# A two-layer hybrid decoder: expert queries made token-major, two heads at a time, and spread over more ticks

## The chip, the cores and the metric

The kernel runs on one core of a Trainium2 chip. Its engines are TensorE (PE; its weight loads are shown apart as PEld), VectorE (DVE), ScalarE (ACT), GpSimd (POOL) and SyncE (SP), each with its own in-order instruction stream; semaphores tie them together. Sixteen DMA engines move data between HBM and the on-chip memory SBUF; matmul results land in PSUM. The metric is the device time of one execution in microseconds, lower is better.

## The reference

The input x is 256 tokens by 1024, fp32. Each of two layers does:

```
h = rms_norm(x, norm1_g)
proj = h @ w_in                      # 1024 x 7184: q, k, v of four branches, 4 merge gates
o_fox, o_lru, o_dil, o_nsa = forgetting attention, recurrent branch,
                             dilated attention, compressed/selected/window attention
merged = sum_b sigmoid(gate_b) * (o_b @ w_br_b);  x += merged @ w_out
h2 = rms_norm(x, norm2_g)
# PEER: 8 heads; each head's query has two halves of 128
q = (h2 @ peer_w_q).reshape(tokens, 8, 2, 128)
# scores of each half against 128 sub-keys, top 16 of each, top 16 of the 256 sums,
# softmax over them; expert e is one row of peer_u and one of peer_v (16384 x 1024 each)
x += sum_e softmax_e * gelu(h2 . peer_u[e]) * peer_v[e]      # 16 experts per head and token
```

and a final RMSNorm follows. The change concerns the query product `h2 @ peer_w_q` (1024 x 2048).

## The kernel before

Tokens are cut into two blocks of 128, so there are four *steps* s (layer s // 2, block s % 2). A step has a *mixer* (everything up to h2 and the queries) and an *expert phase* of 8 *units*, one per head, each with 16 experts. For expert number n of a unit GpSimd gathers 128 rows of 4 KB from `peer_u` (one per token, 512 KB), VectorE takes the dot product of each row with h2 (`dot`, L1568), and GpSimd gathers the matching rows of `peer_v`. A weighted row is added either by TensorE (`weigh`, L856: a diagonal matrix times the row, two halves of 512 columns) or by VectorE (L1594). All rows pass through a ring of 12 tiles (`rows`), so a gather waits until the row 12 places before is used. GpSimd issues u-rows 6 ahead of v-rows.

All engines are written out by one clock of *ticks*: a loop over `tick` on each engine emits what is due at that tick. A tick has no duration; it only sets the order of instructions within an engine's stream. A unit is 32 ticks (one dot every second tick), a step 256. The mixer of step s is a set of generators (`Lane`s) with base `first_tick(s)`, which is 256 x (s - 1): the mixer of step s is interleaved with the experts of step s - 1. Step 0's mixer has nothing beside it. Step 1's base is moved 10 ticks earlier (`EARLY`). `lower_ticks` gives the ticks within a mixer: small projections 21 to 68, gates and branches 70 to 171, output projection 177 to 184, and the queries at 193 to 208 (heads 0 to 3) and 242 to 257 (heads 4 to 7), four matmuls a tick.

A head's query is made transposed (query dimension on the partitions): stationary is a 128 x 128 tile of `peer_w_q`, moving is h2 transposed (`hT`, 128 columns), eight k-steps for each of two halves (L834), into one of two PSUM tiles `pmm`. ScalarE copies the 256 columns to `qT` (L1111), and `pmm_act` counts it. TensorE multiplies it with the sub-keys (`key_scores`, L844), VectorE finds the top 16 (`top`, L1502 on), and GpSimd takes the indices (L1189). Key scores of unit g + 2 are due at tick 16 of unit g; those of units 0 and 1 at `FIRST` and `SECOND`, right after head 0 and head 1.

Weights come through a ring of five slots (`wring`) in loads of 1 MB on SyncE's queue. A load waits until the slot's last user is done (`used_up`): for most chunks that is counted after each pair of k-steps (`w_used`), but for the query weights it is the end of head 3 for the first four loads and of head 7 for the other four. A query load holds 2 k-tiles by 1024 columns (runs of 4 KB in HBM).

`turn` (L558) is four PE transposes of 128 x 128 into the PSUM tile `paux`, which ScalarE empties; `aux_full` and `aux_done` count these uses. `deviation` is ScalarE's Square with a sum and then Sqrt. In the last step ScalarE copies h2 (`hn`) into `pmm`, and from expert row `HP_FROM` on the dots read it there.

## Time and profile before

| | us |
|---|---|
| median of 3 runs | 1939.01 (1936.39 to 1942.72) |
| the profiled execution | 1941.52 |
| its span in the profile | 1939.7 |

The page gives busy times over the span; TensorE's granted clock (PEclk) as a fraction of full speed (0.5 and 1.0 are 1.2 and 2.4 GHz); the rate of DMA in 40 slices of 48.5 us; and the chain of work that ended last. "Share" of DMA is the mean busy share of the 16 DMA engines. In the rows of windows further down the columns are: start and end in us; length; then busy us with the number of instructions in brackets for PE, PEld, DVE, ACT and POOL in this order; PEclk; DMA share; GB/s. In a timeline, instructions of one kind are merged into one line with their count; what stands in square brackets is how long the engine was idle before the first and what released it. An fp32 matmul shows as two records. SPq is SyncE's queue of DMA issues.

### The profile page before, as it was taken

Reading aid. Unit: us, or ns where it says so; the run is one execution under the profiler, and the core shown is the slowest. Engines: PE = TensorE matmul, PEld = TensorE weight load, DVE = VectorE, ACT = ScalarE, POOL = GpSimd, SP = SyncE. Lnnn points to the kernel's source line nnn. Section 1 sums busy time; section 2 is a strip of 40 time slices with the busy share of each in tenths; the row PEclk is TensorE's granted clock in tenths of the full one; section 3 lists DMA queues with packets and bytes.
Section 4 is the critical chain, followed back from the end, with each engine's and each line's share of the span. In section 5 each row is a group of like instructions: output and inputs, shape, how many; then the busy total and the mean of one; then the engine's idle time right before and its main releaser. Section 6 shows DMA issues by size and latency. Waiting matters only on the chain.

```text
span 1939.7 us, 19736 instructions
## 1 busy us (share of the span) xinstructions
PE 1605.5 (83%) x5128; PEld 773.1 (40%) x5128; DVE 1356.5 (70%) x3708; ACT 395.0 (20%) x1214; POOL 1147.4 (59%) x1085
## 2 busy tenths in 40 slices
PE   8998599999786777899888578999988677777776
PEld 3544534454352533444335243444434352222222
DVE  1431477879777776787866767796887687777754
ACT  2421211322120121131212011132212112111111
POOL 2000277556567776565666777664666677777774
PEclk9999899999997889999998889999998898999998
DMA  9656699999999999999999999999999999999997
GB/s 364 239 198 229 270 414 411 408 412 411 407 399 382 391 411 403 403 409 411 411 405 381 407 373 411 410 405 402 393 411 411 396 349 407 400 409 409 409 409 285
DMA packets 211879, 740.24 MB, mean 382 GB/s; under 512 B 21816, under 2 KB 34724, under 8 KB 211768
## 3 DMA queue, kind: packets, MB, share of 16 engines
q0 software_dynamic: 147984, 537.42, 70.2%
q1 hardware_dynamic: 63784, 201.56, 27.0%
q8 instruction: 42, 0.69, 0.1%
q14 instruction: 69, 0.57, 0.1%
HBM read 737.86 MB, written 1.05 MB: 381 GB/s over the span
## 4 chain that ended last, share of the span: by engine, by line
PE 36%; DMA 31%; DVE 13%; issue 11%; POOL 7%; ACT 2%; POOLq 0%; SPq 0%; DVEq 0%; ACTq 0%
DMA rows<-in_peer_v_dram,gidx 27%; PE acc L856 14%; PE pmm L570 11%; POOL rows L1177 7%; PE pmm L834 5%; DVE rows L1568 4%; DMA rows<-in_peer_u_dram,gidx 2%; DVE x L1594 1%; DMA wring<-in_w_in_dram 1%; PE pmm L606 1%; PE psc L630 1%; DMA wring<-in_peer_w_q_dram 1%; PE ppo L654 1%; PE ppo L645 1%; PE paux L558 1%
## 5 line engine op out<-in xcount | busy, mean ns | idle before, releaser
L856 PE MATMUL acc<-rows,diag 128*128 128x512 f32 x1552 | 811.5, 651 | 265.6 <-DMA rows<-in_peer_v_dram,gidx 243.4
L1177 POOL DMA_INDIRECT rows<-in_peer_u_dram,gidx x512 | 549.2, 1073 | 392.7 <-issue 122.2
L1177 POOL DMA_INDIRECT rows<-in_peer_v_dram,gidx x512 | 572.4, 1118 | 191.9 <-issue 134.0
L856 PEld LDWEIGHTS acc<-rows,diag 128*128 128x128 f32 x1552 | 288.4, 202 | 692.6 <-DMA rows<-in_peer_v_dram,gidx 411.2
L1568 DVE CUSTOM_DVE_ANT_0 rows<-rows,hn 128x1024 f32<-128x1024 f32 x388 | 473.5, 1222 | 114.5 <-DMA rows<-in_peer_u_dram,gidx 107.1
L570 PE MATMUL pmm<-wring,hT 128*128 128x512 f32 x1024 | 498.3, 606 | 10.8 <-DMA wring<-in_w_in_dram 6.8
L570 PEld LDWEIGHTS pmm<-wring,hT 128*128 128x128 f32 x1024 | 188.4, 195 | 206.5 <-issue 186.3
L1568 DVE CUSTOM_DVE_ANT_0 rows<-rows,pmm 128x1024 f32<-128x1024 f32 x124 | 151.2, 1220 | 66.5 <-DMA rows<-in_peer_u_dram,gidx 64.6
L1130 ACT ACTIVATE diag<-ident,wv 128x128 f32<-128x128 f32 x388 | 144.4, 393 | 171.3 <-DVE wv L1587 152.2
L1594 DVE SCALAR_TENSOR_TENSOR x<-rows,wv,x 128x1024 f32<-128x1024 f32 x124 | 159.2, 1284 | 20.8 <-DMA rows<-in_peer_v_dram,gidx 20.5
L834 PEld LDWEIGHTS pmm<-hT,wring 128*128 128x128 f32 x1024 | 128.8, 202 | 37.1 <-issue 20.5
L834 PE MATMUL pmm<-hT,wring 128*128 128x128 f32 x1024 | 129.7, 285 | 15.6 <-DMA wring<-in_peer_w_q_dram 14.4
L1189 POOL COPY gidx<-eidx 128x16 uint32<-128x16 uint32 x32 | 14.0, 437 | 189.4 <-DVE eidx L1557 189.2
L1122 ACT ACTIVATE gt<-gin 128x4 f32<-128x4 f32 x128 | 26.1, 204 | 452.6 <-DVE gin L1577 452.6
L948 ACT ACTIVATE proj<-ppo 128x128 f32<-128x128 f32 (+1 forms) x72 | 23.7, 330 | 183.7 <-PE ppo L645 183.4
L1402 DVE TENSOR_REDUCE nmax<-psc 128x1 f32<-128x128 f32 (+1 forms) x72 | 25.6, 355 | 47.1 <-PE psc L630 38.9
L606 PE MATMUL pmm<-wring,oT 128*128 128x512 f32 x112 | 53.4, 612 | 0.0
L1111 ACT ACTIVATE qT<-pmm 128x256 f32<-128x256 f32 x32 | 12.3, 384 | 186.4 <-PE pmm L834 186.4
L654 PEld LDWEIGHTS ppo<-value,proj 128*128 128x128 f32 x216 | 34.9, 192 | 35.4 <-issue 22.3
L630 PE MATMUL psc<-Tk,Tq 64*128 64x128 f32 (+1 forms) x144 | 42.5, 375 | 0.0
L1568 DVE DVE_READ_ACCUMULATOR2_ANT actv<- 128x1 f32 x512 | 42.0, 82 | 0.0
L940 ACT ACTIVATE proj<-psc,nmax 128x128 f32<-128x128 f32 (+1 forms) x72 | 30.2, 420 | 52.6 <-DVE nmax L1402 52.4
(253 smaller groups left out, 1204.6 us busy)
## 6 DMA issues: line engine op xcount, KB each, us to landing
wring<-in_w_in_dram SPq DMA_DIRECT2D x96, 1024.0 KB, 9.6
wring<-in_peer_w_q_dram SPq DMA_DIRECT2D x32, 1024.0 KB, 9.9
wring<-in_w_in_dram SPq DMA_DIRECT2D x16, 1040.0 KB, 9.7
wring<-in_w_out_dram SPq DMA_DIRECT2D x16, 1024.0 KB, 9.2
wring<-in_nsa_w_v_dram SPq DMA_DIRECT2D x8, 1024.0 KB, 31.1
rows<-in_peer_u_dram,gidx POOLq DMA_INDIRECT x512, 11.3
rows<-in_peer_v_dram,gidx POOLq DMA_INDIRECT x512, 11.6
w1k<-in_nsa_w_k_dram SPq DMA_DIRECT2D x2, 2048.0 KB, 22.6
```

The lines of the kernel that those rows point to most:

```text
L570: ins = mmul(pmm[:, half, :], hT[:, k, :], w[:, k % 2, 512 * half:512 * half + 512], start=(k == 0), stop=(k == KC - 1))
L606: ins = mmul(pmm[:, half, :], oT[:, t0 + k, :], w[:, k, 512 * half:512 * half + 512], start=(k == 0), stop=(k == ks - 1))
L630: last = mmul(o, Tq[DH * hq:DH * hq + DH, gq, :], Tk[DH * hk:DH * hk + DH, gk, 0:nk], start=False, stop=not fox, skip_group_check=True)
L654: last = mmul(o, probT[:, i % 2, c * P:(c + 1) * P], value[:, c, vc:vc + DH], start=(c == 0), stop=(c == b))
L834: last = mmul(pmm[:, j % 2, a * P:(a + 1) * P], w[:, k % 2, c:c + P], hT[:, k, :], start=(k == 0), stop=(k == KC - 1))
L856: last = mmul(acc[:, half, :], diag[:, m % NDIAG, :], rows[:, n % ROWS, 512 * half:512 * half + 512], start=first, stop=True, skip_group_c ...
L940: A(prob[:, i % 2, 0:nk], psc[:, i % 2, 0:nk], ACT.Exp, bias=nmax[:, i:i + 1], accum_out=lsum[:, i:i + 1]).then_inc(exp_done, 1)
L1122: A(gt[:, g % 2, c], gin[:, g % 2, c], ACT.Tanh, scale=GELU_S).then_inc(gt2_done, 1)
L1130: A(diag[:, m % NDIAG, :], ident[:, :], ACT.Copy, scale=wv[:, g % 2, k:k + 1]).then_inc(diag_done, 1)
L1177: nc.gpsimd.indirect_dma_start(out=rows[:, n % ROWS, :], out_offset=None, in_=table.rearrange("l e d -> (l e) d"), in_offset=bass.Indirect ...
L1568: V.tensor_tensor_reduce(out=rows[:, r, :], in0=rows[:, r, :], in1=h, scale=1.0, scalar=0.0, op0=ALU.mult, op1=ALU.add, accum_out=actv[:, ...
L1594: STT(x[:, b, :], rows[:, n % ROWS, :], wv[:, g % 2, k:k + 1], x[:, b, :], ALU.mult, ALU.add).then_inc(sums_dve, 1)
```

## The change

- The queries are made token-major, in four *sets* of two heads: stationary is a tile of `hT` (128 tokens), moving are 512 columns of `peer_w_q`, eight matmuls a set. ScalarE copies the set (128 x 512) to `nq` in SBUF, TensorE transposes its four 128 x 128 tiles into `paux` (`turned_queries`), and ScalarE copies them to `qT`. `key_scores` now waits for that copy.
- A query load is 4 k-tiles by 512 columns (runs of 2 KB); its slot is released when its four k-steps are done.
- Ticks: set 0 at 193 to 200 (one matmul a tick), sets 1 to 3 from 205, 225 and 245 at two matmuls in five ticks, the last at 262, which is tick 6 of the next step. The turns are 2 ticks after each set's last matmul (202, 224, 244, 264).
- `EARLY` is gone: step 1's mixer starts on its normal tick. `FIRST` and `SECOND` are three ticks apart, right after turn 0 and behind the first matmul of set 1. `gain1` moves from tick 12 to 13, `HP_FROM` by four rows, and the ScalarE copy of `hn` into `pmm` from tick 3 to tick 11 of the last step.
- The two small gain loads of layer 0 go on ScalarE's DMA queue, at its start.
- ScalarE does a Sqrt of a constant at tick 2 after the last unit.

```diff
--- before.py
+++ after.py
@@ -64,7 +64,8 @@
 
 
 AUX_STEP = ("J0", "J1", "forget", "J2", "Z", "J3", "J5", "J4", "cmp_raw", "cmp_hidden", "cmp_kv",
-            "cmp_scores", "cmp_pT", "cmp_out", "foxT", "dilT", "nsaT", "mT0", "mT1", "h2T0", "h2T1")
+            "cmp_scores", "cmp_pT", "cmp_out", "foxT", "dilT", "nsaT", "mT0", "mT1", "h2T0", "h2T1",
+            "q0", "q1", "q2", "q3")
 
 
 def aux_numbers():
@@ -81,7 +82,7 @@
 
 
 J_SMALL, J_GATE, J_OUT, J_Q = 0, 6, 22, 24
-JOBS = 32
+JOBS = 28
 BY_ACT = [j < J_GATE or j >= J_Q or (j < J_OUT and (j - J_GATE) % 4 < 2) for j in range(JOBS)]
 
 
@@ -103,7 +104,7 @@
 
 TICKS = 256
 KEYS_AT = 16
-HP_FROM = TOPK * PH * (STEPS - 1) + 4
+HP_FROM = TOPK * PH * (STEPS - 1) + 8
 
 
 def by_vector(n):
@@ -117,7 +118,7 @@
 
 
 def lower_ticks():
-    out = {"gain1": 12, "params": 30, "square": 14, "norm": 15, "hT0": 16, "hT1": 18}
+    out = {"gain1": 13, "params": 30, "square": 14, "norm": 15, "hT0": 16, "hT1": 18}
 
     def spread(n, t, num, den):
         got, acc = [], 0
@@ -152,8 +153,9 @@
     out["mT"] = t + 1
     out["out"] = spread(16, t + 5, 2, 1)
     out["x"] = out["out"][-1] + 1
-    q = spread(64, out["x"] + 8, 4, 1) + spread(64, 242, 4, 1)
-    out["q"] = [q[16 * h:16 * h + 16] for h in range(PH)]
+    t = out["x"] + 8
+    out["q"] = [spread(8, t, 1, 1)] + [spread(8, u, 2, 5) for u in (t + 10, t + 30, t + 50)]
+    out["turn"] = [q[7] + 2 for q in out["q"]]
     return out
 
 
@@ -164,16 +166,16 @@
 H0, C0 = E2 + 12, TK["cmp"]
 C1 = C0 + 7
 T_NORM2 = TK["x"] + 2
-FIRST = TK["q"][0][15] + 1 - TICKS
-SECOND = TK["q"][1][15] + 1 - TICKS
-EARLY = 10
-assert TK["out"][-1] < T_NORM2 and T_NORM2 + 5 < TK["q"][0][0] and TK["q"][0][15] < TICKS - 64 + KEYS_AT
-assert TK["q"][3][15] < 242 and TK["q"][7][15] < TICKS + TK["gain1"] - EARLY
+FIRST = TK["turn"][0] + 2 - TICKS
+SECOND = FIRST + 3
+assert TK["turn"][3] + 1 < TICKS + TK["gain1"]
+assert TK["out"][-1] < T_NORM2 and T_NORM2 + 5 < TK["q"][0][0] and TK["turn"][0] + 1 < TICKS - 64 + KEYS_AT
+assert TK["turn"][1] + 1 < TICKS + KEYS_AT
 assert H0 + HP * (HEADS - 1) + 10 <= TK["mT"]
 
 
 def first_tick(s):
-    return TICKS * (s - 1) - (EARLY if s == 1 else 0)
+    return TICKS * (s - 1)
 
 
 class Lane:
@@ -221,6 +223,7 @@
         probT = proj[:, 512:1024].rearrange("p (a k) -> p a k", a=2)
         gate = proj[:, C_LG:C_LG + D]
         merged = proj[:, C_DV:C_DV + D]
+        nq = merged.rearrange("p (a c) -> p a c", a=2)
         value = sb("value", [P, NB, 768])
         Tk = sb("Tk", [P, 11, SEQ])
         Tq = sb("Tq", [P, 9, P])
@@ -403,11 +406,14 @@
                 if first <= n < first + 4:
                     c = n - first
             USED_BEFORE[n] = n_used
-            n_used += c is not None and c % 4 < 3
+            n_used += (n - L_Q) % 2 == 0 if n >= L_Q else c is not None and c % 4 < 3
         USES = n_used
 
         def slot(n):
             return wring[:, n % WSLOTS, :]
+
+        def quad_of(s, n):
+            return slot(LOADS * s + n)[:, 0:2048].rearrange("p (k c) -> p k c", k=4)
 
         def pair_of(s, n, width=D):
             return slot(LOADS * s + n)[:, 0:2 * width].rearrange("p (k c) -> p k c", k=2)
@@ -435,8 +441,10 @@
                 eng.wait_ge(cmp_used, 2 * s + 2)
             elif n < L_GATE[1]:
                 eng.wait_ge(aux_full, AUX[s]["cmp_raw"] + 1)
+            elif (n - L_Q) % 2 == 0:
+                eng.wait_ge(w_used, USES * s + USED_BEFORE[n] + 1)
             else:
-                eng.wait_ge(pmm_full, JOBS * s + J_Q + 4 * ((n - L_Q) // 4) + 4)
+                eng.wait_ge(pmm_full, JOBS * s + J_Q + (n - L_Q) // 2 + 1)
 
         def pmm_free(eng, s, j):
             n = JOBS * s + j - 2
@@ -497,8 +505,6 @@
 
                 sp.dma_start(x[:, 0, :], xr[:, 0, :]).then_inc(x_landed[0], 16)
                 sp.dma_start(ident[:, :], c_ident).then_inc(s_ident, 16)
-                sp.dma_start(rawg[:, :], gains[0].rearrange("(k c) -> k c", c=P)).then_inc(n_landed, 16)
-                sp.dma_start(rawg2[:, :], norm2_g[0].rearrange("(k c) -> k c", c=P)).then_inc(n_landed, 16)
                 for s in range(STEPS):
                     l = s // NB
                     if s and s % NB == 0:
@@ -530,8 +536,10 @@
                     chunk(s, L_OUT, w_out, 0)
                     sp.wait_ge(aux_full, AUX[s]["nsaT"] + 1)
                     sp.dma_start(gain, norm2_g[l].partition_broadcast(P)).then_inc(g_landed, 16)
-                    for c in range(2):
-                        chunk(s, L_Q + 4 * c, peer_w_q, c * D)
+                    for q in range(8):
+                        load(s, L_Q + q, quad_of(s, L_Q + q),
+                             peer_w_q[l].rearrange("(k p) c -> p k c", p=P)[:, 4 * (q % 2):4 * (q % 2) + 4,
+                                                                           512 * (q // 2):512 * (q // 2) + 512])
                 sp.wait_ge(h_done, 2 * STEPS)
                 sp.dma_start(gain, gains[DEPTH].partition_broadcast(P)).then_inc(g_landed, 16)
                 for b in range(NB):
@@ -769,6 +777,10 @@
                         pe.wait_ge(o_done, HEADS * s + HEADS)
                         turn("nsaT", [o_nsa[:, 2 * g:2 * g + 2, :].rearrange("p h d -> p (h d)") for g in range(2)])
 
+                    def turned_queries(q):
+                        pe.wait_ge(pmm_act, act_jobs(JOBS * s + J_Q + q))
+                        turn(f"q{q}", [nq[:, q % 2, c * P:(c + 1) * P] for c in range(4)])
+
                     yield TK["gain1"]
                     if s == 0:
                         pe.wait_ge(s_ident, 16)
@@ -817,27 +829,27 @@
                     turn("h2T0", [x[:, b, k * P:(k + 1) * P] for k in range(4)])
                     yield T_NORM2 + 1
                     turn("h2T1", [x[:, b, k * P:(k + 1) * P] for k in range(4, 8)])
-                    for hd in range(PH):
-                        for a in range(PK):
-                            for k in range(KC):
-                                n = 8 * a + k
-                                yield TK["q"][hd][n]
-                                j = J_Q + hd
-                                if n == 0:
-                                    if hd == 0:
-                                        pe.wait_ge(aux_done, aux["h2T1"] + 1)
-                                    pmm_free(pe, s, j)
-                                w = pair_of(s, L_Q + 4 * (hd // 4) + k // 2)
-                                if hd % 4 == 0 and a == 0 and k % 2 == 0:
-                                    landed(pe, s, L_Q + hd + k // 2)
-                                c = (hd % 4) * 256 + a * P
-                                last = mmul(pmm[:, j % 2, a * P:(a + 1) * P], w[:, k % 2, c:c + P], hT[:, k, :],
-                                            start=(k == 0), stop=(k == KC - 1))
+                    for q in range(4):
+                        j = J_Q + q
+                        for k in range(KC):
+                            yield TK["q"][q][k]
+                            if k == 0:
+                                if q == 0:
+                                    pe.wait_ge(aux_done, aux["h2T1"] + 1)
+                                pmm_free(pe, s, j)
+                            if k % 4 == 0:
+                                landed(pe, s, L_Q + 2 * q + k // 4)
+                            last = mmul(pmm[:, j % 2, :], hT[:, k, :], quad_of(s, L_Q + 2 * q + k // 4)[:, k % 4, :],
+                                        start=(k == 0), stop=(k == KC - 1))
+                            if k == 3:
+                                last.then_inc(w_used, 1)
                         last.then_inc(pmm_full, 1)
+                        yield TK["turn"][q]
+                        turned_queries(q)
 
                 def key_scores(g):
                     s, u = g // PH, g % PH
-                    pe.wait_ge(pmm_act, act_jobs(JOBS * s + J_Q + u))
+                    pe.wait_ge(aux_done, AUX[s][f"q{u // 2}"] + 1)
                     if g >= 1:
                         pe.wait_ge(es_used, g)
                     for a in range(PK):
@@ -876,6 +888,8 @@
             def _(act):
                 A = nc.scalar.activation
                 steps = [0]
+                act.dma_start(rawg[:, :], gains[0].rearrange("(k c) -> k c", c=P)).then_inc(n_landed, 16)
+                act.dma_start(rawg2[:, :], norm2_g[0].rearrange("(k c) -> k c", c=P)).then_inc(n_landed, 16)
 
                 def chain(ins):
                     steps[0] += 1
@@ -1104,11 +1118,17 @@
                     take_h("h2T1", 1, g2T)
                     act.wait_ge(pmm_dve, dve_jobs(JOBS * s + J_OUT + 1))
                     deviation(s, b, 0)
-                    for hd in range(PH):
-                        yield TK["q"][hd][15]
-                        j = J_Q + hd
-                        act.wait_ge(pmm_full, JOBS * s + j + 1)
-                        A(qT[:, hd, :, :], pmm[:, j % 2, 0:256].rearrange("p (a t) -> p a t", a=PK), ACT.Copy).then_inc(pmm_act, 1)
+                    for t, q, half in sorted([(TK["q"][q][7], q, 0) for q in range(4)]
+                                             + [(TK["turn"][q] + 1, q, 1) for q in range(4)]):
+                        yield t
+                        if half == 0:
+                            j = J_Q + q
+                            act.wait_ge(pmm_full, JOBS * s + j + 1)
+                            A(nq[:, q % 2, :], pmm[:, j % 2, :], ACT.Copy).then_inc(pmm_act, 1)
+                        else:
+                            full(f"q{q}")
+                            A(qT[:, 2 * q:2 * q + 2, :, :].rearrange("p h a t -> p (h a t)"), paux[:, :],
+                              ACT.Copy).then_inc(aux_done, 1)
 
                 def final():
                     for b in range(NB):
@@ -1147,9 +1167,11 @@
                         diagonal(n)
                     if -1 <= g < UNITS - 1 and j == 5:
                         softmax_exp(g + 1)
+                    if tick == TICKS * STEPS + 2:
+                        chain(A(stat[:, 3:4], eps[:, :], ACT.Sqrt))
                     for lane in lanes:
                         lane.to(tick)
-                    if tick == TICKS * (STEPS - 1) + 3:
+                    if tick == TICKS * (STEPS - 1) + 11:
                         act.wait_ge(h_done, 2 * STEPS)
                         act.wait_ge(pmm_act, act_jobs(JOBS * STEPS - 1))
                         for half in range(2):
```

## Rows read from the trace of the kernel before

**Rows 1.** The page: busy times, rate in 40 slices, packets and bytes.

```profile
PE 1605.5 (83%) x5128; PEld 773.1 (40%) x5128; DVE 1356.5 (70%) x3708; ACT 395.0 (20%) x1214; POOL 1147.4 (59%) x1085
...
GB/s 364 239 198 229 270 414 411 408 412 411 407 399 382 391 411 403 403 409 411 411 405 381 407 373 411 410 405 402 393 411 411 396 349 407 400 409 409 409 409 285
...
DMA packets 211879, 740.24 MB, mean 382 GB/s; under 512 B 21816, under 2 KB 34724, under 8 KB 211768
```

**Rows 2.** The page: the chain that ended last, by engine.

```profile
PE 36%; DMA 31%; DVE 13%; issue 11%; POOL 7%; ACT 2%; POOLq 0%; SPq 0%; DVEq 0%; ACTq 0%
```

**Rows 3.** Windows: stretch; length, busy us (count); PEclk, DMA share, GB/s.

```profile
1700.00:1720.00 20.00, 15.48 (x32) 5.12 (x30) 18.83 (x53) 3.37 (x12) 14.89 (x17) 1.00 1.03 410
...
560.00:680.00 120.00, 89.42 (x369) 52.83 (x367) 92.05 (x235) 14.76 (x50) 88.78 (x76) 0.86 1.01 386
...
1040.00:1140.00 100.00, 76.94 (x355) 48.70 (x354) 78.12 (x200) 12.86 (x47) 75.12 (x66) 0.91 0.99 376
...
1500.00:1600.00 100.00, 74.94 (x317) 44.94 (x316) 75.87 (x194) 13.49 (x48) 73.33 (x65) 0.90 0.98 374
...
1119.00:1134.00 15.00, 15.00 (x103) 12.13 (x102) 13.92 (x35) 2.50 (x9) 11.72 (x11) 1.00 0.90 307
```

**Rows 4.** Windows of the start-up, the same columns.

```profile
184.00:246.00 62.00, 39.99 (x275) 37.16 (x276) 28.50 (x96) 14.42 (x33) 16.38 (x18) 0.78 0.60 235
...
186.00:204.00 18.00, 17.05 (x133) 16.67 (x131) 11.84 (x49) 1.84 (x6) 1.18 (x2) 0.89 0.00 1
...
184.00:186.00 2.00, 2.00 (x9) 2.00 (x10) 0.00 (x0) 1.98 (x3) 0.00 (x0) 0.50 0.02 6
...
190.00:192.00 2.00, 1.53 (x13) 1.34 (x13) 0.00 (x0) 0.39 (x1) 0.00 (x0) 0.97 0.00 0
...
208.00:222.00 14.00, 3.33 (x12) 2.74 (x13) 6.59 (x15) 0.00 (x0) 8.47 (x9) 0.50 1.02 413
```

**Rows 5.** Start-up timeline: start, us, engine, instructions, [idle before, releaser].

```profile
183.96 6.77 PE L834 MATMUL pmm<-hT,wring 128*128 128x128 f32 x32 [1.23 <-ACT hT L1051]
...
191.21 0.71 PE L844 MATMUL pky<-subT,qT 128*128 128x128 f32 x4 [0.47 <-ACT qT L1111]
...
191.75 3.74 PE L834 MATMUL pmm<-hT,wring 128*128 128x128 f32 x32
...
193.57 0.28 DVE L1514 MATCH_REPLACE8 srest<-tv,pky 128x128 f32<-128x128 f32 x1
...
203.01 1.05 POOL L1177 DMA_INDIRECT rows<-in_peer_u_dram,gidx  x1 [0.92 <-POOL gidx L1189]
...
221.12 14.71 PE L834 MATMUL pmm<-hT,wring 128*128 128x128 f32 x116 [3.73 <-DMA wring<-in_peer_w_q_dram]
...
238.92 0.16 DVE L1447 RECIPROCAL stat<-stat 128x1 f32<-128x1 f32 x1 [20.91 <-ACT stat L887]
```

**Rows 6.** The chain in order of time: start, us, what.

```profile
204.78 16.30 DMA wring<-in_peer_w_q_dram
```

**Rows 7.** Timeline of GpSimd inside a query burst.

```profile
1119.94 1.99 POOL L1177 DMA_INDIRECT rows<-in_peer_v_dram,gidx  x1 [0.30 <-issue]
```

**Rows 8.** Timeline, 162 to 180 us.

```profile
162.72 0.66 PE L558 MATMUL paux<-ident,proj 128*128 128x128 f32 x4 [1.57 <-DVE proj L1438]
...
164.75 0.60 ACT L1047 ACTIVATE hT<-paux 128x512 f32<-128x512 f32 x1 [0.75 <-PE paux L558]
...
165.40 14.00 PE L570 MATMUL pmm<-wring,hT 128*128 128x512 f32 x32 [0.69 <-ACT hT L1047]
```

**Rows 9.** Windows: 1 KB rows loading, then 4 KB rows.

```profile
32.00:36.00 4.00, 4.00 (x10) 1.71 (x9) 1.72 (x11) 0.00 (x0) 0.00 (x0) 1.00 1.11 351
...
40.00:48.00 8.00, 7.99 (x20) 3.34 (x19) 1.46 (x4) 1.37 (x2) 0.00 (x0) 1.00 1.02 413
```

**Rows 10.** Timeline of the tail; chain at the start.

```profile
1933.57 1.28 ACT L887 ACT_TABLE_LOAD   x1
...
2.08 2.65 DMA rope_o<-in_norm_g_dram
```

## The prediction

> **What bounds the kernel now.** I read the page's parts on busy time, traffic and slices first [rows 1]. The core moves 740 MB in 1939.7 us. In most slices from the sixth on the rate stands at 407 to 414 GB/s, and from 1700 to 1720, in the last step, where expert rows run alone, it is 410 [rows 3]. I take 411 as the ceiling: 740.24 MB / 411 is 1801 us, so the span holds 139 us of transfer time lost. The chain [rows 2] agrees that no engine is the bound by itself: TensorE has 36% of it and DMA 31%. So the question for each edit is whether it fills DMA time that is now empty, not what it does to an engine. Most of the loss is in the first five slices (about 89 us: the first step's mixer, bound by TensorE and waiting for nothing that this change touches until its queries) and in the last slice (15 us, the drain). That leaves two places for this change.
>
> The first is the start-up, 184 to 246 us [rows 4]: 235 GB/s over 62 us, that is 62 x (1 - 235/411) = 26.5 us empty. The rows that follow show why. From 186 to 204 nothing moves at all [rows 4]: the first four query chunks and the fifth fill the ring, none is released before head 3 is made, and no row can be fetched before the first indices exist. Then TensorE waits for chunks 5 to 7: a transfer of 16.3 us is in the chain [rows 6], and heads 4 to 7 end only near 235.8 (the 116 records from 221.12) [rows 5]. ScalarE's Square of the next step stands behind the copy of head 7, VectorE's norm behind that Square, and the next dots behind the norm: VectorE is idle 20.9 us up to 238.92 [rows 5], GpSimd waits for its dots, and DMA runs dry a second time.
>
> The second is the query bursts of steps 1 to 3 [rows 3]. Against 411 the three stretches lose 120 x (1 - 386/411) = 7.3, 100 x (1 - 376/411) = 8.5 and 100 x (1 - 374/411) = 9.0 us: 24.8 us. In the burst's core (1119 to 1134) DMA moves 307 GB/s, TensorE is busy all 15 us and all five slots hold weights that wait for head 7, so only rows are in flight, and those are issued by GpSimd at a pace that can stretch: one gather occupies it 1.99 us there [rows 7], the first of all 1.05 [rows 5].
>
> **The change part by part.** *Query matmuls.* Before, a head is 16 fp32 matmuls of 128 moving columns (each has two records), 3.6 us at the full clock (the second head in rows 5 shows 3.74, the end of its last one included), so 28.8 us a step. After, a set of two heads is 8 matmuls of 512 columns; the 16 of that shape from 165.40 (32 records) took 14.00 us [rows 8], 0.875 each, 7.0 us a set and 28.0 a step. The work is the same. The nearest rule is in the Trainium skill, TensorE: Matmul & The Clock Gate, section Back-to-back issue gap: sustained spacing of about 81 ns at 128 columns and 131 ns at 512. By it four narrow against one wide would be 324 to 131, and each step would save some 17 us of TensorE. The rows say 0.90 to 0.875 for these fp32 matmuls, and nothing below rests on the rule.
>
> *Turning.* Four transposes of 0.66 us in all [rows 8] a set, 2.6 us a step on TensorE, and two ScalarE copies of 512 columns (0.60 each [rows 8]) in place of two of 256 (0.39): 1.7 us a step on an engine 20% busy. In steps 1 to 3 the cover is TensorE's idle time right behind the burst (23 to 25% of these stretches [rows 3]). At nothing; without the cover 3 x 2.6 = 8 us.
>
> *Weight slots.* This is the edit that pays. Before, four loads are released at head 3 (tick 208) and four at head 7 (tick 257). After, a slot falls free at ticks 196, 200, 212, 222, 232, 242, 252 and 262, one 1 MB load each. Where only rows move, the free rate is 411 - 307 = 104 GB/s at worst; a load every 10 ticks of some 1.6 us is 66 GB/s. So 66/104 = 63% of the hole is filled where it is deepest and all where it is half as deep. With the burst also cut to 8 ticks, I take two thirds of 24.8: **-16.5 us**. Ends: 0, if the holes are set by engines that are as busy as before, and -24.8.
>
> *Start-up.* Set 0 needs two loads, both long landed, and starts at 184 as before. But TensorE is at its lower level then: 0.50 granted at 184 to 186, 0.97 at 190 to 192 [rows 4]. The first head took 6.77 us for work worth 3.6 [rows 5]. Set 0 does 3.1 us of its 7.0 in the first 6.2 us and ends near 194.1. Copy 0.6, turn 0.66, copy 0.6, key scores 0.7: 196.8 against 191.9. VectorE's top-16 and GpSimd's first gather follow at the old distance, at 207.9 instead of 203.0: **4.9 us late**. Key scores 1 wait for the first pair to be read, 1.7 us behind (from 191.21 with its 0.71 to the read at 193.57) [rows 5]; set 1 then ends near 205.6, set 2 at 214, set 3 at 222, its turn at 223.5, against 235.8. Loads 43 and 44 go at 190.7 and 194.1, 45 near 201.5, the next step's from 205.6. So of 184 to 208 some 14 us stay empty (24 less four loads of 2.55), and after that nothing runs dry: the norm of the next step is at tick 15 now, behind four dots and the first weights. Empty time 26.5 becomes 14 to 16: **-11 us**. Ends: -19 (the first weighted row, by the same steps, comes at about 226 instead of 246) and +6 (the half-clock rival below).
>
> *Step 1's mixer no longer 10 ticks early.* Ten ticks, 17 us, in which rows come with the five preloaded chunks only, at 5 to 10% under the ceiling: +1 (0 to +3).
>
> *Two-KB rows in the query loads.* 1 KB pieces ran at 351 GB/s, 4 KB at 413 [rows 9]; per engine that is 46.7 and 158.7 ns a piece, so 2 KB by a straight line 84 ns or 390 GB/s. 8.39 MB a step cost 1.1 us more: +3.3 over three steps (0 to +5).
>
> *Tail and head.* The Sqrt table is loaded at tick 1026, so the load of 1.28 us between the last Square and Sqrt [rows 10] leaves the end of the path; its new place is among the last diagonals, of which TensorE is still working off earlier ones: -1.3. The two gain loads on ScalarE's queue: one of them is in the chain at 2.08 [rows 10], but the identity and x are issued before it and land about then: -0.2 (0 to -0.5). The ScalarE copy into the last step's PSUM tile moves from tick 3 to 11 and the dots read SBUF four longer: nothing.
>
> **Sum**, from the profiled execution's 1941.5 us (span 1939.7): -11 -16.5 +1 +3.3 -1.3 -0.2 = -24.7, so 1916.8. The median of the runs is 2.5 below that execution, so **1914** on the median's scale, 1.3% faster.
>
> **The rivals.**
> *The holes stay* (GpSimd's pace and TensorE set them). For it: a gather of 1.99 us in the burst [rows 7] where 1.05 was enough at 203 [rows 5], with VectorE busy 13.9 of 15 us [rows 3], and the change leaves VectorE's work alone. Against: 1700 to 1720 has VectorE at 18.8 of 20 and 410 GB/s. What is left is -11 +1 +3.3 -1.5 = -8.2: 1931. The Trainium skill (SBUF, State Buffer, section Who interferes with whom) has this: TensorE and DMA never contend, while a VectorE instruction with two SBUF inputs contends with a GpSimd instruction that reads SBUF. The dots before the last step are of that kind, and the stretched gathers agree; spreading TensorE's work would by itself not shorten them.
> *All is filled:* -19 - 24.8 + 3.3 - 1.5 = -42: 1897. For it: in steps 1 to 3 no load is late in the new order. Against: TensorE at 15 of 15 in the burst [rows 3].
> *No change: TensorE is the second bound.* TensorE is busy 83% over all [rows 1] and full in the mixer's middle, where the time won in the bursts would be waited again; the turns then cost their 8 us: -11 + 8 + 3.3 - 1.5 = -1.2: 1938. Against: those slices move 411 GB/s.
> *Slower: the half clock.* Place: sets 0 to 3 of step 0. TensorE's waits for ScalarE inside each set (0.6 us twice, then 1.7 us) keep the granted clock at 0.50, as it stayed from 208 to 222 between short pieces of work [rows 4]. A set is then 14 us: set 0 ends at 198, the first gather goes at 212.5 (+9.5), the four sets end near 247 against 235.8. ScalarE's copy of set 3 stands ahead of the first tanh of the experts, so the first weighted row comes at some 252, 6 us late; with the holes as they are and +1 +3.3 -1.5 the time is +9: 1948. It decides if the clock is still at 0.50 beyond about 200. Against: it rose at 190 in unbroken work.
>
> **How the numbers follow.** Forecast 0.50; holes stay 0.17; all filled 0.13; no change 0.12; half clock 0.08. The likeliest case is 1914, with 1903 to 1925 as its own range. From 1897 (all filled) to 1937 about 2 in 10 is left out. A difference under 0.3%, 5.8 us, can't be told from none. Faster: nearly all of 0.50, two thirds of 0.17, all of 0.13, a tenth of 0.12, 0.76; same 0.14; slower 0.10.
>
> **What would show it.** The windows of 184 to 246: nothing moving until 186 to 208 less four loads, first gather near 208, sets done by 224, and no VectorE idle of 20 us behind a norm. In steps 1 to 3 the query stretches at 395 GB/s or more, query loads landing one by one between sets. A table load ahead of the last close. Query loads at 390 GB/s where they run alone. Wrong would be: first gather past 211; stretches still at 376 to 386 GB/s; or TensorE waiting for ScalarE at the turns in steps 1 to 3.

## The result: faster by 0.4%, a quarter of what was forecast

| | before | after |
|---|---|---|
| median of the runs, us | 1939.44 (8 runs) | 1933.19 (8 runs) |
| lowest and highest, us | 1936.39 to 1942.72 | 1929.89 to 1934.42 |
| span of the profiled execution, us | 1939.7 | 1931.9 |

The ratio after to before is 0.9961, with a 95% interval of 0.9951 to 0.9971: 6 to 8 us by the medians and the ratio (5.6 to 9.5 by the interval), where 25 were expected, and 1933 where 1914 was forecast. A second set of runs of the same kernel (`e8` below) gave 0.9965 [0.9951, 0.9979]. Its profile is used beside the first, since two executions of one kernel differ by some us in where they lose time.

The page of after: the granted clock and the DMA rate in 40 slices, the packets and the chain by engine. They answer to [rows 1, 2].

```profile
PEclk9999899999999899999998889999999899999998
GB/s 364 242 196 254 338 412 411 408 384 393 413 406 399 410 406 404 399 408 412 409 404 407 386 397 390 410 405 393 391 411 407 399 323 396 394 410 409 409 410 308
DMA packets 220066, 740.16 MB, mean 383 GB/s; under 512 B 21816, under 2 KB 34724, under 8 KB 219960
DMA 33%; PE 28%; DVE 14%; issue 13%; POOL 10%; ACT 1%; POOLq 0%; DVEq 0%; SPq 0%; ACTq 0%
```

The same 740 MB are moved. The fifth slice rose, new low ones stand at the ninth (384), and the one at 1545 to 1594 us is at 323, the lowest after the start-up and before the drain. The chain has lost TensorE time (36% to 28%) to GpSimd (7% to 10%), DMA (31% to 33%) and gaps marked "issue" (11% to 13%).

Windows of after, the columns as ahead of the prediction; they answer to [rows 3, 4, 9], and the last two show a place that the prediction did not look at.

```profile
184.00:246.00 62.00, 45.19 (x118) 20.39 (x117) 39.23 (x133) 16.80 (x37) 26.78 (x27) 0.87 0.83 311
186.00:188.00 2.00, 2.00 (x6) 0.98 (x5) 1.42 (x2) 0.00 (x0) 0.00 (x0) 0.94 0.00 0
194.00:196.00 2.00, 1.50 (x6) 0.68 (x6) 1.08 (x7) 0.00 (x0) 0.00 (x0) 1.00 1.04 398
560.00:680.00 120.00, 85.24 (x182) 34.73 (x183) 86.97 (x218) 16.22 (x49) 86.24 (x75) 0.90 1.03 405
1040.00:1140.00 100.00, 74.56 (x154) 30.76 (x155) 71.32 (x183) 11.38 (x36) 71.89 (x65) 0.87 1.01 398
1500.00:1600.00 100.00, 71.50 (x157) 28.93 (x155) 75.19 (x189) 15.61 (x44) 72.86 (x62) 0.91 0.97 361
1700.00:1720.00 20.00, 15.71 (x32) 5.26 (x32) 17.29 (x45) 3.47 (x13) 14.89 (x17) 1.00 1.03 410
380.00:440.00 60.00, 55.42 (x203) 27.50 (x202) 40.38 (x117) 15.78 (x54) 30.90 (x30) 0.94 1.01 390
440.00:460.00 20.00, 17.93 (x56) 8.18 (x55) 18.81 (x47) 4.26 (x16) 10.28 (x9) 1.00 1.00 374
```

Of the three query stretches the first two came up from 386 and 376 to 405 and 398 GB/s. The third fell from 374 to 361. At 380 to 460 before had this:

```profile
380.00:440.00 60.00, 59.94 (x221) 29.82 (x218) 47.57 (x131) 16.98 (x59) 33.84 (x34) 1.00 1.03 412
440.00:460.00 20.00, 17.24 (x54) 7.81 (x54) 18.80 (x55) 3.63 (x13) 10.11 (x11) 1.00 1.03 410
```

**Where the time came and went.** The start of a unit's first u-gather is a clock that every kernel has. This table, worked out from those starts, says how much earlier than in the profile of before (minus) a kernel begins units 0, 1, 3, 4, 8, 16, 22 and 25 (four units a quarter step; unit 8 is the first of step 1's experts), and by how much its span differs at the end:

```
us against before        u0     u1     u3     u4     u8    u16    u22    u25    end
after                  +2.7  -16.0  -20.8   -8.9  -10.2  -10.6  -11.1   -5.6   -7.8
e8 changed again       +6.6  -11.8  -17.3   -6.8   -7.1   -7.0   -6.9   -5.7   -7.2
e1 head start          +6.4  -10.7   -4.9   -5.3   -6.3   -8.9  -10.1  -10.7  -11.8
e2 spread undone       +2.8  -17.5  -22.5  -12.1  -14.2  -12.6  -13.4  -13.0  -15.8
e3 before, no head s.  -0.7   -9.7  -14.8   -3.5   -6.6   -5.8   -5.3   -7.2   -7.9
e4 late slots          +3.1  -15.0  -15.0   -4.1   -8.0   -3.6   -0.9   -3.8   -5.4
e5 before, one input   +1.9   +1.7   +3.0   +3.5   +1.5   -1.8   -0.5   -7.7   -9.1
e6 after, one input    +7.2  -13.9  -15.0   -8.8   -7.4  -10.5  -10.9  -16.9  -19.7
e7 all sets packed     +6.6  -12.8  -18.4   -7.5   -0.4   +2.5   -3.3   -1.9   -4.1
e9 last step packed    +4.2  -15.7  -21.7   -9.9  -12.2   -9.4  -12.7  -12.7  -14.0
e10 idle loads         +4.4  -13.9  -18.7   -8.0   -6.8   -7.0   -7.1   -7.9   -6.0
e12 as e9, again       +6.7  -13.5  -18.5   -8.0  -10.0   -7.2   -7.4   -9.9  -11.1
```

So the changed kernel wins 16 us at the start-up, stands 20.8 ahead at unit 3, loses 12 of that within unit 3 alone, gains 2 over the next 18 units, in two of whose stretches DMA ran fuller, and loses 5 from unit 22 to unit 25, where the last step makes its queries. In e8 the same kernel loses 10.5 in unit 3, gains nothing from unit 4 to 22 and loses 1.2 from 22 to 25. One row is one execution, good to some 4 us: the loss in unit 3 is in both, the other two are within that. The profile of e2 is of its fastest run (1925.69 us), 4 us under its median.

### The profile page after: what moved, and what is told of

Read it like the earlier page. It is cut to its first block, busy times and chain, and to the rows that moved or that the text cites. A ratio compares the mean times of both kernels' runs of the same rounds, so it can differ in the third digit from the quotient of the medians.

```text
span 1931.9 us, 18356 instructions
## 1 busy us (share of the span) xinstructions
PE 1601.7 (83%) x4424; PEld 701.4 (36%) x4424; DVE 1355.6 (70%) x3708; ACT 403.0 (21%) x1215; POOL 1154.9 (60%) x1085
## 4 chain that ended last, share of the span: by engine, by line
DMA 33%; PE 28%; DVE 14%; issue 13%; POOL 10%; ACT 1%; POOLq 0%; DVEq 0%; SPq 0%; ACTq 0%
DMA rows<-in_peer_v_dram,gidx 26%; PE pmm L578 12%; PE acc L868 11%; POOL rows L1199 10%; DMA rows<-in_peer_u_dram,gidx 5%; DVE rows L1590 4%; DVE x L1616 2%; DMA wring<-in_w_in_dram 2%; PE pmm L842 1%; PE pmm L614 1%; PE psc L638 1%; PE ppo L662 1%; PE ppo L653 1%; DVE proj L1460 1%; PE paux L566 1%
## 5 line engine op out<-in xcount | busy, mean ns | idle before, releaser
L868 PE MATMUL acc<-rows,diag 128*128 128x512 f32 x1552 | 802.5, 643 | 278.9 <-DMA rows<-in_peer_v_dram,gidx 249.1
L1199 POOL DMA_INDIRECT rows<-in_peer_u_dram,gidx x512 | 557.5, 1089 | 398.5 <-PE acc L868 121.8
L1590 DVE CUSTOM_DVE_ANT_0 rows<-rows,hn 128x1024 f32<-128x1024 f32 x392 | 478.4, 1223 | 139.1 <-DMA rows<-in_peer_u_dram,gidx 133.0
L868 PEld LDWEIGHTS acc<-rows,diag 128*128 128x128 f32 x1552 | 281.5, 198 | 713.8 <-DMA rows<-in_peer_v_dram,gidx 433.5
L578 PE MATMUL pmm<-wring,hT 128*128 128x512 f32 x1024 | 498.4, 606 | 9.6 <-DMA wring<-in_w_in_dram 6.2
L578 PEld LDWEIGHTS pmm<-wring,hT 128*128 128x128 f32 x1024 | 189.7, 196 | 208.6 <-issue 190.7
L1590 DVE CUSTOM_DVE_ANT_0 rows<-rows,pmm 128x1024 f32<-128x1024 f32 x120 | 146.4, 1220 | 70.1 <-DMA rows<-in_peer_u_dram,gidx 68.5
L842 PE MATMUL pmm<-wring,hT 128*128 128x512 f32 x256 | 128.5, 621 | 1.2 <-ACT hT L1065 1.2
L842 PEld LDWEIGHTS pmm<-wring,hT 128*128 128x128 f32 x256 | 51.8, 207 | 64.1 <-issue 62.7
L1456 DVE SCALAR_TENSOR_TENSOR rope_t<-proj,pmm 128x512 f32<-128x512 f32 x24 | 16.5, 687 | 28.7 <-PE pmm L614 28.5
```

Source lines behind the costliest of these rows:

```text
L578: ins = mmul(pmm[:, half, :], hT[:, k, :], w[:, k % 2, 512 * half:512 * half + 512], start=(k == 0), stop=(k == KC - 1))
L842: last = mmul(pmm[:, j % 2, :], hT[:, k, :], quad_of(s, L_Q + 2 * q + k // 4)[:, k % 4, :], start=(k == 0), stop=(k == KC - 1))
L868: last = mmul(acc[:, half, :], diag[:, m % NDIAG, :], rows[:, n % ROWS, 512 * half:512 * half + 512], start=first, stop=True, skip_group_c ...
L1199: nc.gpsimd.indirect_dma_start(out=rows[:, n % ROWS, :], out_offset=None, in_=table.rearrange("l e d -> (l e) d"), in_offset=bass.Indirect ...
L1590: V.tensor_tensor_reduce(out=rows[:, r, :], in0=rows[:, r, :], in1=h, scale=1.0, scalar=0.0, op0=ALU.mult, op1=ALU.add, accum_out=actv[:, ...
```

## The experiments

The ratios are to the kernel before, with 95% intervals. "Empty" time of a stretch is its length less its bytes over 411 GB/s.

**e8, the changed kernel again.** No edit.

> The changed kernel once more, unchanged, beside the three others on the same chip: 1933 within 3 us. Its profile tells how far a single profile's unit lengths can be read: what differs by as much between its two profiles (units 22 to 24 are 147.4 us in the first, 5 more than before) is no effect of an edit.

Measured 1934.34 us, 0.9965 [0.9951, 0.9979]. The three query stretches of this execution:

```profile
560.00:680.00 120.00, 84.81 (x179) 34.44 (x178) 87.82 (x218) 19.15 (x55) 86.77 (x75) 0.90 1.03 405
1040.00:1140.00 100.00, 71.68 (x156) 29.40 (x155) 72.55 (x184) 12.55 (x39) 73.61 (x65) 0.91 1.01 393
1500.00:1600.00 100.00, 73.66 (x160) 30.18 (x160) 75.16 (x189) 15.36 (x45) 74.66 (x65) 0.91 0.97 366
```

The order 405, 393, 366 repeats 405, 398, 361: the third stretch is worse than before in both.

**e1, step 1's head start put back into the changed kernel.** Step 0's sets are packed at ticks 193, 205, 216 and 227 so that they end before it.

```diff
+    out["q_first"] = [spread(8, u, 1, 1) for u in (t, t + 12, t + 23, t + 34)]
...
+EARLY = 10
 def first_tick(s):
-    return TICKS * (s - 1)
+    return TICKS * (s - 1) - (EARLY if s == 1 else 0)
...
+    tq, tt = (TK["q_first"], TK["turn_first"]) if s == 0 else (TK["q"], TK["turn"])
```

> The changed kernel with the 10-tick head start of step 1's mixer given back; to make room, step 0 has its four query sets at one matmul a tick (ticks 193, 205, 216, 227 on), the other steps as in the changed kernel. Theory A, the lost head start: the changed kernel is 18 to 20 us ahead at the start of units 1 to 3 and only 8.7 ahead at unit 4, since unit 3 takes 72.0 us against 61.1 and units 11 and 19, whose mixers never had a head start, take 65 and 71 in both kernels. Then unit 3 takes about 61 us here and the time is 8 to 11 us under the changed kernel's 1933: 1922 to 1925. Rival, the start-up gain is only borrowed: rows that ran ahead meet full DMA rings and are paid back wherever the mixer is; then unit 3 (or 2 or 4) still eats some 10 us and the time is 1931 to 1935.

Measured 1931.37 us, 0.9946 [0.9932, 0.9959]. Unit 3 is short again (59.6 us), as theory A had it, but the time is the rival's.

**e3, the head start taken out of the kernel before.**

```diff
-    return TICKS * (s - 1) - (EARLY if s == 1 else 0)
+    return TICKS * (s - 1)
```

> The kernel before with one edit: step 1's mixer starts on its normal tick. The norm of step 1 then stands behind the first dots and weights, not ahead of them. Theory A: the 20 us in which VectorE waited go (units 1 to 3 some 5 to 9 us earlier), unit 3 grows from 61 to some 71 us, and both together leave 1938 to 1945. Rival, that this edit is the whole of the start-up gain: units 1 to 3 are 18 us earlier as in the changed kernel, and the time is 1930 to 1934.

Measured 1935.4 us, 0.9976 [0.9964, 0.9988]: this alone makes the kernel before 4.7 us faster, between its two expectations.

The two together say what the head start does. With it, unit 3 takes 60.1 us (before) and 59.6 (e1). Without it, 72.0 (after), 71.4 (e3) and 70.9 (e4). So its removal costs 11 to 12 us at unit 3. But with it units 0 to 2 are slower: by unit 3 e1 leads by 4.9 us, after by 20.8, and e3, which has nothing of the new start-up, by 14.8. Cost and gain nearly cancel: on balance the removal gave 4.7 us in the kernel before, and in the changed kernel the head start, together with the packed sets of step 0 that e1 needs, seems better by 3 us or so (0.9946 against 0.9961 and 0.9965, intervals that overlap).

Timeline of after in unit 3, five records of it: start, length, engine, line, what, and the idle time before it with what ended it.

```profile
380.33 1.34 POOL L1199 DMA_INDIRECT rows<-in_peer_v_dram,gidx  x1 [0.30 <-issue]
402.93 3.78 PE L868 MATMUL acc<-rows,diag 128*128 128x512 f32 x4 [3.36 <-DMA rows<-in_peer_v_dram,gidx]
407.52 0.94 POOL L1199 DMA_INDIRECT rows<-in_peer_u_dram,gidx  x1 [5.26 <-PE acc L868]
408.36 0.37 SPq L492 DMA_DIRECT2D wring<-in_w_in_dram  x1
408.76 0.22 DVE L1433 COPY rope_o<-ppo 128x64 f32<-128x64 f32 x1 [7.34 <-PE ppo L662]
```

The row gathered at 380.33 lands 22.6 us later, since DMA is full (two 1 MB loads of weights were issued at 381.68). TensorE stands 3.4 us for it at 402.93, in order, in front of the mixer's matmuls. VectorE waits 7.3 us for one of those, GpSimd 5.3 us for ring tiles, and then DMA runs short (284 GB/s, where before has 409). In unit 3 of e1 no row takes longer than 14.5 us to land. That the late rows are what lengthens the unit is read from this chain; no run tests it alone.

```profile
425.00:430.00 5.00, 5.00 (x17) 2.38 (x16) 4.72 (x20) 0.66 (x4) 3.84 (x4) 1.00 0.88 284
```

**e4, the slots released as before, in the changed kernel.** All else (ticks, sets, order) stays.

```diff
-            elif (n - L_Q) % 2 == 0:
-                eng.wait_ge(w_used, USES * s + USED_BEFORE[n] + 1)
             else:
-                eng.wait_ge(pmm_full, JOBS * s + J_Q + (n - L_Q) // 2 + 1)
+                eng.wait_ge(pmm_full, JOBS * s + J_Q + (2 if n - L_Q < 4 else 4))
```

> The changed kernel, but query slots are released as before, four at the end of the second set and four at the end of the fourth. Nothing else differs. If the early release is what fills the start-up, loads 6 to 8 of step 0 come late, the sets end some 10 us later and units 1 to 3 are 8 to 12 us later than in the changed kernel: 1941 to 1945 by theory B (steps 1 to 3 unmoved). By theory C the holes of steps 1 to 3 come back too: 1950 or more. If the release is worth nothing anywhere: 1933.

Measured 1936.13 us, 0.9978 [0.9967, 0.9988]: the early release seems to be worth 2 to 3 us (its interval overlaps those of after and e8), where the expectation had 8 at least. Its start-up window and its last query stretch:

```profile
184.00:246.00 62.00, 44.08 (x112) 19.08 (x111) 37.46 (x127) 16.43 (x35) 28.15 (x26) 0.90 0.68 268
1500.00:1600.00 100.00, 71.91 (x171) 29.29 (x170) 79.31 (x198) 17.21 (x49) 79.20 (x67) 0.98 1.01 392
```

The start-up falls from 311 to 268 GB/s, and the last stretch rises from 361 to 392. The leads in the table say the same: e4 is 5.8 us behind after at unit 3 and 10.2 at unit 22, and 1.8 at unit 25. Since e4 reaches unit 22 ten us later, its window holds other work than that of after; by units the reading is the same (units 21 to 24 stand 5.2 us empty in e4, 13.9 in after and 11.5 in e8). The last three query loads of the last step are issued 28.5, 34.3 and 55.8 us after the start of unit 22 in after, 48.5 to 49.6 us in before, and 63.3 to 64.3 us in e4. No other weights follow them, so what moves early is missing late.

**e2, the spread undone in the changed kernel.** The sets are bursts of one matmul a tick, at 193, 203, 242 and 252.

```diff
-    out["q"] = [spread(8, t, 1, 1)] + [spread(8, u, 2, 5) for u in (t + 10, t + 30, t + 50)]
+    out["q"] = [spread(8, u, 1, 1) for u in (t, t + 10, 242, 252)]
```

> The changed kernel with the spread alone undone: sets 0 and 1 at ticks 193 to 210, sets 2 and 3 at 242 to 259, one wide matmul a tick. Theory B, the spread is worth nothing because in the query stretches rows come at GpSimd's pace (a gather takes 1.1 to 1.26 us there, 0.94 where the dots read h2 from PSUM): units 6 to 8, 14 to 16 and 22 to 24 keep their lengths within 2 us, time within 3 us of the changed kernel, 1930 to 1936, although the DMA rate in the bursts falls back towards 380 GB/s. Theory C, as I predicted it: the filled holes are real time; then some 10 to 16 us are lost, 1943 to 1949. If the spread itself costs (units 22 to 24 are 5 us longer in the changed kernel), the time is 1926 to 1930.

Measured 1929.55 us, 0.9945 [0.9931, 0.9959]. The stretches are at 405, 391 and 376 GB/s, against 405, 393 and 366 of e8. The spread, of which the forecast made much, was worth nothing here and seems to have cost some 3 us (the interval overlaps those of after and e8).

**e7, all sets packed (ticks 193 to 236 in every step), h2 of the last step read from PSUM eight rows earlier, from its first row on.**

```diff
-    out["q"] = [spread(8, t, 1, 1)] + [spread(8, u, 2, 5) for u in (t + 10, t + 30, t + 50)]
+    out["q"] = [spread(8, u, 1, 1) for u in (t, t + 12, t + 23, t + 34)]
-HP_FROM = TOPK * PH * (STEPS - 1) + 8
+HP_FROM = TOPK * PH * (STEPS - 1)
...
-                    if tick == TICKS * (STEPS - 1) + 11:
+                    if tick == TICKS * (STEPS - 1) - 8:
```

> The changed kernel with all four query sets of every step packed into ticks 193 to 236 (one wide matmul a tick, a turn behind each set), which lets the last step's dots read h2 from PSUM from their first row on (the copy is at tick 760, HP_FROM is 384). By theory B the spread can be undone at no cost (1929.6 against 1933 when it was), and unit 24, at 47 to 49 us with gathers of 1.04 to 1.09, shrinks to the 41.5 us of units 25 to 31: 1923 to 1928. If the packed sets crowd TensorE out of weighing rows (four sets in 44 ticks), units 6, 14 and 22 grow by 3 us or more each and the time is 1933 to 1940.

Measured 1933.92 us, 0.9961 [0.9946, 0.9975], the same as the changed kernel. Unit 24 is shorter as expected (43.8 us against 47.0 in after), but the time is not. Units 8 and 16, which follow the packed sets of steps 1 and 2, stand 6.5 and 7.0 us empty (0.2 and 2.4 in after): weights pulled forward leave a hole behind.

**e5 and e6, dots with one input.** In the kernel before (e5) and in the changed one (e6) a dot sums the gathered row alone, without multiplying by h2. The rows, their number and their order of gathering are as before; the product with h2 is left out, and nothing is written back to the row. A dot takes as long as before (1.22 us).

```diff
-    V.tensor_tensor_reduce(out=rows[:, r, :], in0=rows[:, r, :], in1=h, scale=1.0,
-                           scalar=0.0, op0=ALU.mult, op1=ALU.add,
-                           accum_out=actv[:, k:k + 1]).then_inc(dots_done, 1)
+    V.tensor_reduce(actv[:, k:k + 1], rows[:, r, :], AX.X, ALU.add).then_inc(dots_done, 1)
```

> The kernel before, but VectorE's dot product with h2 is left out: each gathered row is only summed over its 1024 columns (one SBUF input in place of two, nothing written back to the row, about the same duration). Everything else, all DMAs and all matmuls included, stays. Theory B, GpSimd's pace: its gathers take 0.94 us wherever the dots read h2 from PSUM and 1.04 to 1.26 where they read it from SBUF, because the second SBUF input stands in their way. Then they are near 0.94 to 1.0 in all units, the burst stretches rise from 374 to 386 GB/s to 400 or more, units 7, 8, 15, 23 and 24 shorten by 3 to 8 us each, and the time falls by 15 to 30 us, to 1910 to 1925. Rival, TensorE's bursts set the holes: gathers shorten or not, but the stretches stay at 374 to 390 GB/s and the time within 6 us of 1939.

> The changed kernel with the same dot product left out. Theory B: the same fall as for the kernel before, so that the difference between the two stays at what the start-up gives, 5 to 11 us (1900 to 1918 here). Theory C, that spreading pays once GpSimd is no longer in the way: with fast gathers the spread fills what the bursts leave, and the difference between the two grows to 15 us or more.

Measured 1930.85 us, 0.9944 [0.9927, 0.9962] (e5), and 1921.22 us, 0.9898 [0.9882, 0.9914] (e6). Both fell by less than theory B said (to 1910 to 1925 and 1900 to 1918). The gathers as groups of the page (busy us, mean ns, idle before and its end), first of after, then of e6:

```profile
L1199 POOL DMA_INDIRECT rows<-in_peer_u_dram,gidx x512 | 557.5, 1089 | 398.5 <-PE acc L868 121.8
L1199 POOL DMA_INDIRECT rows<-in_peer_v_dram,gidx x512 | 573.4, 1120 | 170.3 <-issue 140.9
```

```profile
L1199 POOL DMA_INDIRECT rows<-in_peer_v_dram,gidx x512 | 499.8, 976 | 170.6 <-issue 140.4 <-DVE actv L1590 22.9 <-PE acc L868 7.3
L1199 POOL DMA_INDIRECT rows<-in_peer_u_dram,gidx x512 | 499.0, 975 | 517.8 <-PE acc L868 185.5 <-DVE x L1614 152.5 <-issue 106.9
```

GpSimd spends 132 us less on the same 1024 gathers. The stretches of e5, the kernel before with its bursts and its late slots, run at

```profile
560.00:680.00 120.00, 91.97 (x372) 54.47 (x370) 91.56 (x196) 15.97 (x51) 78.00 (x80) 0.86 1.01 388
1040.00:1140.00 100.00, 76.93 (x354) 48.22 (x353) 80.67 (x169) 12.54 (x45) 68.03 (x68) 0.89 1.01 395
1500.00:1600.00 100.00, 77.15 (x321) 45.13 (x319) 78.22 (x160) 15.01 (x48) 67.18 (x69) 0.88 1.02 406
```

and those of e6 at

```profile
560.00:680.00 120.00, 84.85 (x180) 34.48 (x181) 87.86 (x181) 18.87 (x54) 71.52 (x74) 0.91 1.03 405
1040.00:1140.00 100.00, 70.18 (x152) 28.50 (x152) 72.04 (x153) 12.54 (x39) 61.91 (x64) 0.92 1.02 401
1500.00:1600.00 100.00, 76.70 (x175) 31.72 (x174) 82.34 (x180) 19.44 (x53) 69.46 (x71) 0.93 1.02 400
```

The third stretch is the one that moves most, 374 to 406 in e5 and 361 to 400 in e6, and with it 6 to 7 us (from unit 22 to unit 25 e5 gains 7.3 and e6 6.0 on before, where after loses 5.4 and e8 1.2). In e5 the second stretch rises too (376 to 395), and the first hardly (386 to 388). So the three holes of the kernel before had not one cause: faster gathers alone fill the last, half of the second and next to nothing of the first, which the early slots fill (405 in after, 388 in e4). The difference between the two kernels, 9.6 us of median, did not shrink when the slow gathers went: the gain of the change does not come from relief of GpSimd.

**e10, loads that nobody reads.** Four more loads of 1 MB go behind the last step's query loads, into the slots that fall free from then on.

```diff
+for i in range(4):
+    load(STEPS, i, pair_of(STEPS, i),
+         w_in[DEPTH - 1].rearrange("(k p) c -> p k c", p=P)[:, 2 * i:2 * i + 2, 0:D])
 sp.wait_ge(h_done, 2 * STEPS)
```

> The changed kernel with four more 1 MB loads of weights behind the last step's query loads, which nobody reads: the last step has no next step, so its slots, freed at ticks 212 to 262, stay empty in the changed kernel. 4.2 MB are 10.2 us of DMA at 411 GB/s. Theory B: between the last query load and the point from which dots read PSUM the rows come at GpSimd's pace and DMA has 14 us to spare, so these loads cost nothing: the ratio stays at 0.996 within 0.0015, and the rate of 1500 to 1600 us rises from 361 to 400 GB/s or so. If DMA, or its contention with the rows, sets the pace there, the time grows by 5 to 10 us, ratio 0.999 to 1.002.

Measured 1934.23 us, 0.9965 [0.9952, 0.9977]: 4.2 MB more, 10 us of DMA at 411 GB/s, and no time for it beside the 0.9961 and 0.9965 of the changed kernel. The window of its last query stretch:

```profile
1500.00:1600.00 100.00, 73.61 (x156) 29.59 (x156) 73.60 (x187) 14.06 (x43) 75.09 (x66) 0.90 1.02 406
```

406 GB/s where after has 361, with VectorE and GpSimd as busy as there. DMA had room in the third hole that nothing asked for, and the room was not what the rows waited for.

**e11, query loads with runs of 4 KB, in the changed kernel.**

```diff
-    load(s, L_Q + q, quad_of(s, L_Q + q),
-         peer_w_q[l].rearrange("(k p) c -> p k c", p=P)[:, 4 * (q % 2):4 * (q % 2) + 4,
-                                                       512 * (q // 2):512 * (q // 2) + 512])
+    load(s, L_Q + q, pair_of(s, L_Q + q),
+         peer_w_q[l].rearrange("(k p) c -> p k c", p=P)[:, 2 * (q % 4):2 * (q % 4) + 2,
+                                                       1024 * (q // 4):1024 * (q // 4) + 1024])
```

> The changed kernel with one thing altered: a query load takes 2 k-tiles by 1024 columns (runs of 4 KB in HBM) instead of 4 k-tiles by 512 columns (runs of 2 KB). Bytes, slots, ticks and waits are the same; the query product is then made from other columns of peer_w_q than the reference asks, so other experts are chosen. Theory A, the term of the forecast: 2-KB runs move at 398 instead of 413 GB/s, 0.8 us a step, and the three later steps are bound by DMA: 2 to 3 us faster than the changed kernel, about 1931, ratio 0.9950. Theory B: the 2-KB pieces share the DMA engines with 4-KB rows and the loads do not set the end anywhere after the start-up: no difference, ratio 0.9960 to 0.9965, 1933 to 1934.

Measured 1933.11 us, 0.9955 [0.9942, 0.9969]. It lies between the two expectations and its interval holds both; the 3.3 us of the forecast (0.9944 to 0.9948) are not seen and are not excluded either.

**e9 and e12, bursts in steps 0 to 2 as in e2, and the last step's sets packed at 193 to 236 as in e7, with h2 read from PSUM from the last step's first row on.** e12 is the same kernel once more.

```diff
+HP_FROM = TOPK * PH * (STEPS - 1)
...
+    out["q"] = [spread(8, u, 1, 1) for u in (t, t + 10, 242, 252)]
+    out["q_last"] = [spread(8, u, 1, 1) for u in (t, t + 12, t + 23, t + 34)]
...
+    tq, tt = (TK["q_last"], TK["turn_last"]) if s == STEPS - 1 else (TK["q"], TK["turn"])
...
+                    if tick == TICKS * (STEPS - 1) - 8:
```

> Steps 0 to 2 with the two bursts (sets 0 and 1 at ticks 193 to 210, sets 2 and 3 at 242 to 259), early slot release kept; the last step alone has its four sets packed into 193 to 236 and its dots read h2 from PSUM from their first row on. By theory B this has the better half of two runs: the bursts (ratio 0.9945) and a unit 24 of 43.8 in place of 45.3 us, so 1925 to 1929 against 1940 for the kernel before, ratio 0.992 to 0.994. Packing all steps gave no gain (0.9961), since its loads come early and units 8 and 16 then stand 6.5 and 7.0 us empty; the last step has no unit behind it that could miss them. If packing costs in the last step too, it is 0.995 or more.

> The version with bursts in steps 0 to 2 and the last step's queries packed at ticks 193 to 236, once more, in one job with a variant of the changed kernel, to see whether its gain stands: if it is real, a ratio of 0.993 to 0.9945 again and an interval that does not reach the changed kernel's 0.9961 to 0.9965; if it was chance, 0.9955 to 0.9965.

Measured 1927.68 us, 0.9935 [0.9922, 0.9949], and 1928.54 us, 0.9934 [0.9921, 0.9947]. This beats both kernels: 12 to 13 us under the kernel before, some 5 under the changed one, whose intervals (from 0.9951 on) these two do not reach. Its last query stretch is at 376 and 365 GB/s in the two profiles, no better than e2's 376, so packing the last step is not shown to be what helps; what e2, e9 and e12 share is that the spread is undone.

## Why the prediction missed, by its own steps

**The bound.** Right as a floor, and no more than that. DMA at 410 or so was the ceiling, and the empty time (span less bytes over 411 GB/s) went from 138.6 to 131.0 us with a span 7.8 us shorter. But with equal bytes that is so by definition. What the forecast took from it, that DMA time filled is time won, is what e10 refutes: 4.2 MB more in the same time.

**The start-up (-11).** Right in the size of the window, and in the main in mechanism. The window of 184 to 246 went from 235 to 311 GB/s: 62 x (311 - 235)/411 = 11.5 us less empty (e8: 302, 10.1). The timeline of after answers to [rows 5]:

```profile
183.34 8.56 PE L842 MATMUL pmm<-wring,hT 128*128 128x512 f32 x16 [1.23 <-ACT hT L1065]
188.50 11.88 SPq L492 DMA_DIRECT2D wring<-in_peer_w_q_dram  x3
193.93 0.71 PE L856 MATMUL pky<-subT,qT 128*128 128x128 f32 x4 [0.69 <-ACT qT L1130]
197.24 6.17 PE L842 MATMUL pmm<-wring,hT 128*128 128x512 f32 x14
204.59 7.03 PE L842 MATMUL pmm<-wring,hT 128*128 128x512 f32 x16
205.74 1.05 POOL L1199 DMA_INDIRECT rows<-in_peer_u_dram,gidx  x1 [0.92 <-POOL gidx L1211]
212.81 7.03 PE L842 MATMUL pmm<-wring,hT 128*128 128x512 f32 x16
```

Set 0 took 8.6 us and not 10.1, because the granted clock had risen by 186 (0.94 in 186 to 188) and not near 190. So the first gather came at 205.74, 2.7 us after that of before, where 207.9 was said. In e8 all of the start-up stands 3.7 us later (set 0 at 187.00, first gather at 209.66). Sets 1 to 3 end near 203.4, 211.6 and 219.8, a little ahead of the forecast, and the 20-us idle of VectorE is gone. The half clock rival did not come: the level rose within set 0. The sets and slots bring this (e1, with the head start kept, has 310 GB/s; e4, with late slots, 268), but it is no clean sum: e3, whose only edit is the head start taken out, has 267. At unit 4, behind the start-up and the head start, the forecast had -11 + 1 = -10, and the leads are 8.9 (after) and 6.8 us (e8).

**Step 1's head start (+1).** Wrong by an order in both of its halves. The term looked only at how full DMA was in ten ticks. Unit 3, in which the mixer and the rows collide, became 11 to 12 us longer, and units 0 to 2 some 15 us shorter (14.8 in e3; 15.9 between e1 and after). That the two cancel was luck, not working.

**The query stretches (-16.5).** This is the step that failed, and most of the miss. From unit 4 to unit 25 the lead was to grow by some 16 us; it shrank by 3.3 us in after and by 1.2 in e8. The empty time of units 5 to 8, 13 to 16 and 21 to 24, which hold the three stretches:

```
us empty          units 5-8  13-16  21-24   sum
before                 7.5    9.3    9.5   26.3
after                  2.0    6.8   13.9   22.7
e8 changed again       3.1    5.0   11.5   19.6
e2 spread undone       2.9    6.1    9.3   18.3
e4 late slots          6.8    9.7    5.2   21.7
e5 before, one input   6.4    5.8    1.1   13.3
e10 idle loads         3.2    5.0    1.6    9.8
e6 one input           3.5    4.4    3.0   10.9
```

Steps 1 and 2 did about what was said (from 7.5 to 2.0 or 3.1, from 9.3 to 6.8 or 5.0; two thirds were forecast). But little of it reached the end: the lead grows from 8.9 to 11.1 us between units 4 and 22 in after, and not at all in e8 (6.8 to 6.9). What was filled at one place was in part empty at another (units 17 to 20 from 4.1 to 7.1 us, e8 6.6). Two flaws in the working explain it. First, I counted weight slots falling free up to tick 262 in all three steps. Those of ticks 222 to 262 take the loads of the next step, and the last step has none, in before as in after: the last query load of after is issued at 1513.96, and once it has landed, some 12 us later, rows come alone up to 1600, at GpSimd's pace. With two of its three late query loads moved forward (see e4) the last stretch could only get emptier. The window of 1540 to 1600 in after, and GpSimd's gathers in it as groups (count, busy us, mean ns, idle before):

```profile
1540.00:1600.00 60.00, 43.44 (x99) 17.54 (x97) 46.19 (x113) 11.15 (x31) 47.88 (x40) 0.94 0.93 330
```

```profile
L1199 POOL DMA_INDIRECT rows<-in_peer_u_dram,gidx x19 | 25.4, 1339 | 6.3 <-issue 4.6 <-PE acc L868 1.7
L1199 POOL DMA_INDIRECT rows<-in_peer_v_dram,gidx x20 | 23.3, 1166 | 6.1 <-issue 5.5 <-PE acc L868 0.6
```

Of 12.4 us that it stands idle, 10.1 are the 0.3 us between two gathers; it waits for ring tiles 2.3 us in all. The single gathers take 0.94 to 1.99 us:

```profile
1543.24 1.81 POOL L1199 DMA_INDIRECT rows<-in_peer_v_dram,gidx  x1 [0.31 <-issue]
1545.35 1.18 POOL L1199 DMA_INDIRECT rows<-in_peer_u_dram,gidx  x1 [0.30 <-issue]
1546.84 0.95 POOL L1199 DMA_INDIRECT rows<-in_peer_v_dram,gidx  x1 [0.31 <-issue]
1548.10 1.99 POOL L1199 DMA_INDIRECT rows<-in_peer_u_dram,gidx  x1 [0.30 <-issue]
```

39 gathers of 0.524 MB in 60 us are 341 GB/s, and the window agrees with 330. e10 (load to spare: 406) and e6 (faster gathers: 400) close the hole in two different ways; only e6's saves time, since rows are what the end waits for. Second, filling DMA with weights sooner is worth something only if weights are what the next wait is for. With rows as the last to come, the bytes are the same and in the main change places. Against e4, after gains 5.4 us between units 4 and 22 and loses 8.4 of lead between 22 and 25, and e7, whose weights come earliest, has its holes in units 8 and 16. For steps 1 and 2 this second flaw is argued from the leads; no run shows wait by wait that it was rows there.

**Two-KB rows (+3.3).** Oversized. The loads ran at 398 GB/s alone, not 390, which makes 0.8 us a step (that is a window of 2 us, 194 to 196), and e11 neither finds nor excludes it.

**The turns (nothing).** Right in the main. TensorE's busy time went from 1605.5 to 1601.7 us with 16 sets and 64 transposes, and the group of the wide matmuls shows next to no wait:

```profile
L842 PE MATMUL pmm<-wring,hT 128*128 128x512 f32 x256 | 128.5, 621 | 1.2 <-ACT hT L1065 1.2
```

Of the turns themselves, the last one of each of steps 1 to 3 does wait 0.69 us for ScalarE's copy (at 682.10, 1141.80 and 1591.03), and the other nine wait for nothing: 2 us in all. The matmuls take 128.5 us against the 129.7 of the narrow form in before, and nothing of the saving that the Trainium skill (TensorE: Matmul & The Clock Gate, section Back-to-back issue gap) would give for wide matmuls in place of narrow ones. Here, in fp32, the trace decides against it, as the prediction had it.

**Tail and head (-1.3 and -0.2).** Right. From the start of the last Square to the end of the span it was 7.3 us (1932.40 to 1939.7) and is 6.1 (1925.82 to 1931.9). At the start ScalarE's first Square begins at 4.99 instead of 5.38 us. The table load of after, which answers to [rows 10], now runs beside matmuls that still wait for rows:

```profile
1915.88 1.28 ACT L1171 ACT_TABLE_LOAD   x1
```

**The rivals.** Nearest was "the holes stay", 1931, which had a chance of 0.17. Its reason, GpSimd's pace, holds for the last step and in part for step 2, and fails for step 1 (e5: 406, 395 and 388 GB/s). The rule that it was set beside, in the Trainium skill (SBUF, State Buffer, section Who interferes with whom), has a VectorE instruction with two SBUF inputs contend with a GpSimd instruction that reads SBUF. e5 and e6 agree: with one input the mean gather falls from 1.10 to 0.98 us. It is 0.94 to 0.96 already in units 25 to 31 of after, where the dots take h2 from PSUM and still write the row back, so it is the second SBUF input that matters and not the write. Of the gathers of after 229 take longer than 1.2 us, and 197 of these run beside a dot with two SBUF inputs; in e6 52 are left, 36 of them beside the other VectorE instruction of that kind (`x<-rows,wv,x`).

**What stays open.** Why undoing the spread gains 3 to 5 us is not settled. At unit 22 the leads of e2, e9 and e12 are 13.4, 12.7 and 7.4 us against 11.1 and 6.9 in after and e8, little more than two executions differ by. At unit 25 they are 13.0, 12.7 and 9.9 against 5.6 and 5.7. But e1, which keeps the spread in steps 1 to 3, stands at 10.7 there, and no window stands out. Nor is it known whether packing the last step, or reading h2 from PSUM eight rows earlier, adds anything to e2 (0.9945 and 0.9935, intervals that overlap).

## What to carry to other kernels

Before you fill a hole in DMA with earlier loads, count which loads exist at that place in each repetition, the last above all, and ask whether they or the other stream (here rows, issued by GpSimd) are what the end waits for. If it is the other stream, the same bytes only move their hole. An experiment that adds unread loads into the hole shows in one run whether its bandwidth was ever the thing wanted. And a head start that fills one unit may cost another as much: price both units, and not only the ticks that it moves.

## What was not expected of the hardware

- A gather of 128 rows of 4 KB occupies GpSimd 0.94 us where the dots read one operand from SBUF (0.95 on the mean of units 25 to 31 of after), and up to 1.99 us, 1.15 on the mean of units 0 to 23, where they read two. With the 0.30 us between gathers this is 1.24 us or about 420 GB/s at best and 1.54 us (60 over 39) or 341 in 1540 to 1600 of after: from above what DMA moves to well under it.
- Four unread loads of 1 MB beside the rows cost nothing measurable (0.9965 against 0.9961 and 0.9965).
- TensorE's granted clock did not rise at the same place each time. Set 0 starts at 183.34 in after and at 183.43 in e10, whose program is the same up to there; but in 186 to 188 after has 0.94 and e10 0.50, and e10's first gather comes 1.7 us later.
